# Transposed values for the grouped heads, earlier reciprocals, and modulation sums shared with GpSimd

### Which function is being tuned?

```python
mod_x = (silu(c) @ w_mod + b_mod)                 # 6 * 1024 columns: shift, scale, gate, twice
hx, hc = modulate(rmsnorm(x), sh1x, sc1x), modulate(rmsnorm(ctx), sh1c, sc1c)
# four difference heads: two softmaxes of width 64, values of width 128
o1 = attend(q[..., 0], k[..., 0], dv); o2 = attend(q[..., 1], k[..., 1], dv)
od = rmsnorm(o1 - lam * o2, subln_g) * (1 - lambda_init)
# eight query heads of width 64 that share two key and value heads
og = attend(gq, gk, gv)
x = x + g1x * (concatenate([od, og]) @ w_out)     # 512 keys: 256 of ctx, 256 of x
x = x + g2x * peer(modulate(rmsnorm(x), sh2x, sc2x))
```

### Which lines change?

The grouped units' reciprocals are taken one step earlier, and ScalarE scales the exponentials by them in place (`act_scale`) before they are turned. The value product then has the values as the held operand and `PT` as the moving one, so that its result is already transposed, one head in each half of the partitions; it is copied to `orow` and used by `out_sums` as it is, with no transposes. Products share one bank of `ps`, and `values(m)` waits for the rows of unit m-1. GpSimd sums modulation vectors 1 and 3 and half of 5, as a product and an addition for each part; VectorE sums the rest, in other places. The total of vector 5 adds both halves on TensorE.

```diff
-MODB_EARLY = 21
-MODB_PARTS = (2, 2, 2, 2, 2, 2, 2, 2, 3, 3, 3, 2, 0, 0, 0, 0)
+MODB_EARLY = 11
+MODB_DVE = [(i, k) for i in (0, 2, 4, 5) for k in range(4 if i == 5 else 8)]
+MODB_PARTS = (2, 2, 1, 1, 1, 1, 1, 1, 1, 2, 2, 2, 0, 0, 0, 0)
...
+        def mod_summed(eng, i):
+
+            if i not in (1, 3):
+                eng.wait_ge(mod_sum, (KD, 0, 2 * KD, 0, 3 * KD, 3 * KD + KD // 2)[i])
+            if i in (1, 3, 5):
+                eng.wait_ge(mod_steps_pool, (0, 2 * KD - 1, 0, 4 * KD - 2, 0, 5 * KD - 3)[i])
+
         def mod_part(dve, *parts):
 
             for p in parts:
-                i, k = p // KD, p % KD
-                acc, weight = macc[:, i % 2, :], slot(MODB_SLOT[i])[:, k, :]
+                i, k = MODB_DVE[p]
+                acc, weight = macc[:, 0, :], slot(MODB_SLOT[i])[:, k, :]
                 if k == 0:
                     wait_slot(dve, MODB_SLOT[i])
-                    dve.wait_ge(modcol_done, max(MOD_A, MOD_A + i - 1))
+                    dve.wait_ge(modcol_done, MOD_A + (0, 0, 1, 0, 3, 5)[i])
                     ins = nc.vector.tensor_scalar(acc, weight, sil2[:, k, 0:1], None, ALU.mult)
                 else:
                     ins = nc.vector.scalar_tensor_tensor(acc, weight, sil2[:, k, 0:1], acc, ALU.mult, ALU.add)
                 ins.then_inc(mod_sum, 1)
                 dve.wait_ge(mod_sum, p + 1)
+
+        def mod_part_pool(pool, i, ks, steps):
+
+            acc = macc[:, 1, :]
+            wait_slot(pool, MODB_SLOT[i])
+            pool.wait_ge(modcol_done, MOD_A + i - 1)
+            for k in ks:
+                weight, scale = slot(MODB_SLOT[i])[:, k, :], sil2[:, k, 0:1].broadcast_to([P, 512])
+                if k == ks[0]:
+                    nc.gpsimd.tensor_tensor(acc, weight, scale, ALU.mult).then_inc(mod_steps_pool, 1)
+                else:
+                    nc.gpsimd.tensor_tensor(mterm, weight, scale, ALU.mult).then_inc(mod_steps_pool, 1)
+                    steps += 1
+                    pool.wait_ge(mod_steps_pool, steps)
+                    nc.gpsimd.tensor_tensor(acc, acc, mterm, ALU.add).then_inc(mod_steps_pool, 1)
+                steps += 1
+                pool.wait_ge(mod_steps_pool, steps)
+            return steps
...
+        def act_scale(act, m):
+
+            act.wait_ge(probs_ready, m + 1)
+            for s in range(2):
+                last = nc.scalar.activation(E[:, m % 2, s, :], E[:, m % 2, s, :], ACT.Copy, scale=rz4[:, m % 4, s:s + 1])
+            last.then_inc(scaled, 1)
...
-                for s in range(2):
-                    last = nc.scalar.activation(orow[:, c, t * P + s * HD:t * P + (s + 1) * HD],
-                                                src[:, s * HD:(s + 1) * HD], ACT.Copy, scale=rz4[:, m % 4, s:s + 1])
+                last = nc.scalar.activation(grouped_rows(c)[:, t - DIFF, :], src, ACT.Copy)
...
+            pool.wait_ge(silu_ready, 2)
+            steps = mod_part_pool(pool, 1, range(KD), 0)
+            steps = mod_part_pool(pool, 3, range(KD), steps)
+            mod_part_pool(pool, 5, range(KD // 2, KD), steps)
             pool.wait_ge(first_ids, 1)
...
-                pe.wait_ge(mod_sum, KD * (i + 1))
+                mod_summed(pe, i)
                 if i < 2:
                     nc.tensor.matmul(ps[:, bank, :], ones, macc[:, i % 2, :], start=True, stop=True).then_inc(modcol_done, 1)
                     return
                 for jj in range(4):
-                    last = nc.tensor.matmul(ps[:, bank, 2 * jj:2 * jj + 2], macc[:, i % 2, jj * P:(jj + 1) * P],
-                                            ones[:, 0:2], start=True, stop=True)
+                    for a in range(2) if i == MOD_B - 1 else (i % 2,):
+                        last = nc.tensor.matmul(ps[:, bank, 2 * jj:2 * jj + 2], macc[:, a, jj * P:(jj + 1) * P],
+                                                ones[:, 0:2], start=(a == 0 or i < MOD_B - 1),
+                                                stop=(a == 1 or i < MOD_B - 1))
                 last.then_inc(modcol_done, 1)
...
-                pe.wait_ge(probs_ready, m + 1)
+                pe.wait_ge(*((probs_ready, m + 1) if t < DIFF else (scaled, of_kind(m))))
...
-                if m >= 2:
-                    pe.wait_ge(pv_out, m - 1)
+                if m >= 1:
+                    pe.wait_ge(pv_out, m)
                 at = 256 * (m % 2)
                 if t < DIFF:
                     for kc in range(4):
                         last = nc.tensor.matmul(ps[:, LAST_VALUES if m == 15 else 6, at:at + P], PT[:, m % 2, 0, kc * P:(kc + 1) * P],
                                                 vrow[:, kc, t * P:(t + 1) * P], start=(kc == 0), stop=(kc == 3))
                 else:
-                    for s in range(2):
-                        for kc in range(4):
-                            last = nc.tensor.matmul(ps[:, 6, at + s * HD:at + (s + 1) * HD],
+                    for kc in range(4):
+                        for s in range(2):
+                            last = nc.tensor.matmul(ps[s * HD:(s + 1) * HD, 6, at:at + P],
+                                                    vrow[:, kc, 512 + s * HD:512 + (s + 1) * HD],
                                                     PT[:, m % 2, s, kc * P:(kc + 1) * P],
-                                                    vrow[:, kc, 512 + s * HD:512 + (s + 1) * HD],
-                                                    start=(kc == 0), stop=(kc == 3))
+                                                    start=(kc == 0), stop=(kc == 3), skip_group_check=True)
                 last.then_inc(pv_done, 1)
...
+                c = 1 if bank in (2, 3) else 0
                 for i in steps:
                     k = OUT_ORDER[i]
-                    last = nc.tensor.matmul(ps[:, bank, :], oT[:, k, :], out_weight(n, k), start=(i == 0),
+                    heads = oT[:, k, :] if k < DIFF else grouped_rows(c)[:, k - DIFF, :]
+                    last = nc.tensor.matmul(ps[:, bank, :], heads, out_weight(n, k), start=(i == 0),
...
-                    turned(0, range(4, KD), 7)
                 elif m == 11:
                     pe.wait_ge(rows_ready, 2)
-                    pe.wait_ge(o_out, 1)
+                    pe.wait_ge(mod_out, MOD_A + 5)
                     turned(0, range(4), 7)
                 elif m == 12:
-                    pe.wait_ge(o_out, 2)
+                    pe.wait_ge(o_out, 1)
...
-            turned(1, range(4, KD), 4)
...
+                if m >= 1:
+                    act_pt(act, m - 1)
                 if m >= 2:
                     act_rows(act, m - 2)
-                if m >= 1:
-                    act_pt(act, m - 1)
+                if t >= DIFF:
+                    act_scale(act, m)
                 if m == 8:
                     act.wait_ge(pv_out, 7)
                     nc.scalar.activation(head_sq[0], orow[:, 0, 0:512].rearrange("p (h d) -> p h d", d=P), ACT.Square)\
                         .then_inc(sq_done, 1)
                 elif m == 10:
                     roots(4, 3)
-                elif m == 11:
-                    heads_in(1, range(4, KD), 7)
                 elif m == 12:
...
-            mod_part(dve, 0, 1, 2, 3)
+            mod_part(dve, 0, 1, 2)
             dve.wait_ge(in_used, in_end(0))
             rotated(0, 2, 1)
             in_rest(dve, 7)
-            mod_part(dve, 4, 5)
+            mod_part(dve, 3)
             in_rest(dve, 8)
-            mod_part(dve, 6, 7)
+            mod_part(dve, 4)
             rotated(0, 3, 2)
             in_rest(dve, 9, 10)
-            mod_part(dve, 8, 9, 10)
+            mod_part(dve, 5, 6)
             in_rest(dve, 11)
-            mod_part(dve, 11, 12)
+            mod_part(dve, 7)
...
-            mod_part(dve, *range(13, MODB_EARLY))
+            mod_part(dve, *range(8, MODB_EARLY))
...
-                attn_probs(m)
+                if units()[m][1] < DIFF:
+                    attn_probs(m)
                 if m + 2 < 16:
                     attn_max(m + 2)
+                if m + 1 < 16 and units()[m + 1][1] >= DIFF:
+                    attn_probs(m + 1)
```

More of the change, by code:

```diff
@@ L264, in program @@
         macc = modrow
+        mterm = sb("mterm", [P, 512])[:, :]
         E = area(18, 2, 2, 512)
@@ L375, in program @@
         tile_done, tile_act, tile_dve = sem("tile_done"), sem("tile_act"), sem("tile_dve")
-        sil4_ready, mod_sum = sem("sil4_ready"), sem("mod_sum")
+        sil4_ready, mod_sum, mod_steps_pool = (sem(n) for n in ("sil4_ready", "mod_sum", "mod_steps_pool"))
         a_raw, a_hi, a_lo, a_used = sem("a_raw"), sem("a_hi"), sem("a_lo"), sem("a_used")
@@ L384, in program @@
         pt_done, pt_act, pv_done, pv_out = (sem(n) for n in ("pt_done", "pt_act", "pv_done", "pv_out"))
+        scaled = sem("scaled")
         gd_ready, gb_done, gb_out = sem("gd_ready"), sem("gb_done"), sem("gb_out")
@@ L675, in units, with of_kind, grouped_rows @@
             return [(c, t) for c in range(NC) for t in UNIT_HEADS[c]]
+        def of_kind(m):
```

(26 more changed lines are left out.)

### What did one profiled run look like?

How to read it: one execution, slowest core, us unless ns; L and a number is a source line. 1 busy time by engine, 2 the same in 40 slices (tenths; PEclk the granted TensorE clock), 3 DMA queues, 4 the chain that set the end, 5 groups by cost and what they waited for, 6 DMA issues and landing times.

```text
span 1464.9 us, 16512 instructions
## 1 busy us (share of the span) xinstructions
PE 1320.8 (90%) x5504; PEld 879.2 (60%) x5504; DVE 1109.2 (76%) x2316; ACT 636.5 (43%) x1322; POOL 311.1 (21%) x308
## 2 busy tenths in 40 slices
PE   9998899897897979697987799999999999999998
PEld 3876655453342534253443346678888877788887
DVE  6688857966767776776667677869997577799974
ACT  5344733322222222222222126567776445777752
POOL 0000004344444333344434330001110000011100
PEclk9999999999898989898898899999999999999999
DMA  9624468999999999999999996434445434355540
GB/s 394 268 115 195 158 246 346 415 421 422 419 421 421 422 421 421 420 412 421 418 421 400 417 386 262 172 116 171 174 174 200 160 118 157 115 182 200 193 144 29
DMA packets 50436, 416.31 MB, mean 284 GB/s; under 512 B 5552, under 2 KB 5680, under 8 KB 7088
## 3 DMA queue, kind: packets, MB, share of 16 engines
q0 software_dynamic: 36864, 268.45, 44.3%
q1 hardware_dynamic: 13488, 146.82, 26.2%
HBM read 414.20 MB, written 1.05 MB: 283 GB/s over the span
## 4 chain that ended last, share of the span: by engine, by line
PE 54%; DVE 21%; DMA 15%; issue 5%; ACT 3%; POOL 2%; DVEq 0%; SPq 0%; POOLq 0%; ACTq 0%
PE ps L1510 11%; PE ps L1223 9%; DMA ring<-in_uv,ids 8%; PE ps L1512 6%; DMA arena<-in_uv,ids 5%; PE ps L1302 4%; PE ps L1304 4%; PE ps L1303 4%; DVE ring L2260 4%; DVE arena L2260 2%; DMA ring<-in_b1w 2%; PE ps L1045 2%; PE ps L934 2%; PE ps L936 2%; PE ps L935 2%
## 5 line engine op out<-in xcount | busy, mean ns | idle before, releaser
L1223 PE MATMUL ps<-ring,arena 128*128 128x512 f32 x632 | 297.3, 621 | 53.1 <-ACT arena L1736 53.1
L2260 DVE CUSTOM_DVE_ANT_0 ring<-ring,arena 128x1024 f32<-128x1024 f32 x158 | 190.5, 1223 | 84.9 <-DMA ring<-in_uv,ids 84.2
L1223 PEld LDWEIGHTS ps<-ring,arena 128*128 128x128 f32 x632 | 123.7, 199 | 216.3 <-issue 152.4
L1510 PE MATMUL ps<-hpair,arena_r 128*128 128x512 f32 x704 | 249.0, 399 | 0.0
L617 DVE TENSOR_TENSOR arena_r<-ring,arena_r 128x1024 fp32r<-128x1024 f32 x152 | 185.6, 1224 | 61.3 <-ACT arena_r L602 58.5
L1223 PE MATMUL ps<-arena 128*128 128x512 f32 x392 | 189.2, 628 | 47.3 <-ACT arena L1736 47.1
L819 POOL DMA_INDIRECT ring<-in_uv,ids x158 | 168.5, 1066 | 233.7 <-PE ps L1223 176.3
L1512 PE MATMUL ps<-hpair,arena_r 128*128 128x256 f32 x704 | 198.0, 281 | 0.0
L602 ACT ACTIVATE arena_r<-ring 128x1024 fp32r<-128x1024 f32 x152 | 159.2, 1054 | 60.0 <-PE ps L1304 57.9
L819 POOL DMA_INDIRECT arena<-in_uv,ids x98 | 104.4, 1065 | 353.6 <-issue 240.2
L1223 PEld LDWEIGHTS ps<-arena 128*128 128x128 f32 x392 | 77.9, 202 | 150.2 <-issue 92.9
(11 more groups left out here) (337 smaller groups left out, 2037.5 us busy)
## 6 DMA issues: line engine op xcount, KB each, us to landing
ring<-in_lw SPq DMA_DIRECT2D x39, 2048.0 KB, 7.8
ring<-in_b1w SPq DMA_DIRECT2D x14, 2048.0 KB, 8.7
ring<-in_b1w SPq DMA_DIRECT2D x9, 1024.0 KB, 16.9
ring<-in_lw SPq DMA_DIRECT2D x8, 1024.0 KB, 5.1
wqb<-in_wq SPq DMA_DIRECT2D x4, 1024.0 KB, 9.0
arena<-in_wq SPq DMA_DIRECT2D x3, 1024.0 KB, 13.4
ring<-in_uv,ids POOLq DMA_INDIRECT x158, 16.8
ring<-in_lw SPq DMA_DIRECT2D x2, 1088.0 KB, 10.0
```

Source lines behind the costliest of these rows:

```text
L1223: last = nc.tensor.matmul(ps[:, 4 + 2 * c + b, :], diag[:, k % 4, :], vrows[place(n, k)][:, b * 512:(b + 1) * 512], start=(n == c and k == 0),
L1510: nc.tensor.matmul(ps[:, bank, :].rearrange("p (t n) -> p t n", t=2), high_of(l, p)[:, cols_], hpair[:, :, k, :], start=(k == 0), stop=Fal ...
L2260: V.tensor_tensor_reduce(out=urows[at], in0=urows[at], in1=hrow[:, c, :], scale=1.0, scalar=0.0, op0=ALU.mult, op1=ALU.add, accum_out=dots ...
```

### How fast was the old version?

| what | value |
|---|---|
| median of three runs | 1464.42 us |
| profiled execution, its own time | 1466.92 us |
| its span | 1464.9 us |
| busy over the span: PE, DVE, ACT, POOL | 90%, 76%, 43%, 21% |
| chain that ended last: PE, DVE, DMA | 54%, 21%, 15% |
| 120 to 140 us, busy: PE, DVE, ACT, POOL | 13.85, 16.14, 11.67, 0.00 us |
| 140 to 160 us | 17.84, 16.46, 12.42, 0.00 us |
| 160 to 180 us | 17.63, 17.92, 15.42, 0.00 us |
| 180 to 200 us | 19.83, 8.91, 10.28, 0.00 us |
| in the chain: first scores of attention start | 126.61 us |
| in the chain: maximum that VectorE takes next behind the first unit | 132.03 us |
| in the chain: last stretch of the chunk's output sums ends | 203.66 us |
| granted TensorE clock, 0 to 220 us | 1.00 |
| DMA share of 16 engines, 240 to 340 us | 1.00 to 1.02 |

### What was predicted before the run?

The prediction took ScalarE to limit the grouped row and GpSimd's second sum the first half of attention. Winning 2 us, losing 1 and winning 2 made about 3 us, giving 1461.2 us, range 1455.0 to 1467.0.

### Faster or slower?

New time over old: 1.0113, so slower.

The changed kernel takes 1482.14 us (median of four runs, 1479.84 to 1483.58) against 1464.15 us before (1462.68 to 1464.97): 18.0 us slower by the medians. The ratio of the times is 1.0113, 95% interval 1.0100 to 1.0126; the quotient of the two medians, 1.0123, lies inside it. The profiled execution's own time is 1479.84 us and its span 1478.0 us (before: 1466.92 and 1464.9). It is the fastest of the four, and the profiled execution before is slower than all four of its kernel, so the two profiles lie only 13.1 us apart.

The account below looks back on a forecast made before the run.

Parts of the forecast that it names:

- the 2 us that it counted on in the first half: First half of attention: 2 us won, little ahead of the old schedule because GpSimd's sums set a floor.
- the 2 us in the last units: Last units of attention: 2 us won by the dropped transposes and shorter waits.
- The strongest way to the other side: Attention: GpSimd and VectorE slow each other, TensorE stands at second sum's total, ScalarE adds 2 us; 1468 us, slower chance 0.22.
- The floor that the prediction drew at 158.10 us: First half of attention: GpSimd's second sum, from near 132 us, needs 26 us; its total began at 158.10 us before.
- The value products: TensorE, eight grouped units: 15.2 us falls to 7 if array halves overlap, 1.9 to about 1.0 us a unit.
- ScalarE's two scalings: ScalarE, each grouped unit: two added 512-wide scalings cost 1.2 us, less about 0.3 us for row copies that merge.
- its 4.6: ScalarE's claimed total per grouped unit after the change, about 4.6 us, with scalings, exponentials and copies.
- the 3.5 us that VectorE's lost parts were to bring: VectorE in attention: of ten parts removed there, some five lie between a maximum and the next turn, 3.5 us.
- The grouped row: Units 8 to 11, 18.85 us before: TensorE's gain nearly all lost to ScalarE; 1 us lost counted, perhaps 2.
- Passage to the end: After attention's output sums, about 204 us: expert loads keep DMA engines full, so time won reaches the end whole.

### Why was the prediction wrong?

The prediction was 1461.2 us, faster, with a range of 1455 to 1467; measured were 1482.14 us, 18.0 us slower than before. Three of its steps failed: the sum priced the slowing of VectorE by GpSimd at nothing, it priced nothing ahead of attention, and the 2 us that it counted on in the first half and the 2 us in the last units weren't there even with GpSimd nearly silent.

**The main cause: GpSimd's sums slow VectorE.** The prediction took 20 modulation parts off VectorE at 0.75 us each as a gain, and charged GpSimd's work only with its own length. In the changed kernel VectorE's 24 parts between 60 and 200 us average 1.05 us, up to 1.78, and VectorE's busy time over the kernel is 1110.1 us, before 1109.2. With GpSimd's arithmetic cut to 16 of 512 columns, its waits and all places kept, the parts are back at 0.751 us and the ratio to the kernel before falls from 1.0113 to 1.0039: about 10.8 us of the loss, 13.1 by the medians. Moving the sums alone, with the old attention units, gave the whole loss (1484.29 against 1465.31 us, ratio 1.0126); the new attention units alone gave 1.0011. Of VectorE's instructions, those with an operand in `ps` (PSUM, TensorE's output memory) kept their time (0.69 us). Those with two operands in SBUF took longer where they met a GpSimd instruction: a part up to 1.78 us for 0.75, a subtraction 1.95 for 1.23. So did TENSOR_SCALAR, which has one: the first part of a vector took 1.27 us for 0.48. The Trainium skill, page "SBUF — State Buffer", section "🔬 SBUF: two separate sides", says that VectorE and GpSimd share a pair of ports that one instruction holds as an exclusive lock for its whole length, and that a VectorE instruction in a two-port performance mode competes for it, or one with two SBUF inputs against a GpSimd instruction that reads SBUF. The traces here agree, in both directions: GpSimd's 128x512 addition took 1.30 us and up to 2.16, and where both engines had work, from 75 to 81 us, their instructions ended in turns.

**What was left out: the stretch ahead of attention.** The prediction took attention, from 127 us on, for the place where the change acts, and priced nothing ahead of it. More than half of the late finish arises there: attention starts 8.5 us late. GpSimd's first vector falls on 60 to 83 us, when VectorE prepares the projection weights; and vector 0's last part now stands behind more of that work. The weights' loads are issued in order, and one of them waits for vector 0 until 89.7 us instead of 78.4. The last projection weights stand behind it: they are asked for at 90.1 us instead of 82.0 and land at 102.5 instead of 91.1. With GpSimd nearly silent attention still began at 130.9 us; with vector 0's parts put back in their old places as well, at 126.1 us, and the ratio fell from 1.0039 to 1.0009, 4.4 us for the places (2.7 by the medians, each against the kernel before on its own chip). With the parts put back but GpSimd at work, attention began at 134.3 us and the kernel took 1480.56 us: the places won little as long as VectorE was slowed.

**The strongest way to the other side had the cause, not the path.** It said that GpSimd and VectorE slow each other, that GpSimd's second sum ends at 162 us or later and that TensorE stands at its total, for 1468 us. GpSimd did end at 163.0 us, but that the figure fits is luck: it began at 142.2 us, not at 132, because attention was late, and took 20.8 us for its fifteen instructions, not 26. TensorE asked for this total at 171.86 and never waited for it. What TensorE waited for were VectorE's combined probabilities (5.0 us idle behind L2140) and VectorE's own part of vector 2. The floor that the prediction drew at 158.10 us did not bind.

**The half clock.** The prediction left TensorE's clock out. Before the change it was granted 1.00 up to 220 us. In the changed kernel TensorE stood idle for 5.0 us up to 151.55, and the granted clock went to 0.50, 1.2 of 2.4 GHz, and stayed there until 162:

```profile
148.00:150.00 2.00, 0.00 (x0) 0.00 (x0) 1.89 (x4) 0.10 (x2) 1.84 (x3) 0.71 0.00 0
150.00:152.00 2.00, 0.45 (x2) 0.45 (x3) 1.97 (x2) 0.00 (x0) 1.92 (x2) 0.50 0.00 0
...
158.00:160.00 2.00, 2.00 (x6) 0.50 (x5) 0.33 (x1) 0.00 (x0) 1.92 (x2) 0.50 0.97 410
...
162.00:164.00 2.00, 2.00 (x11) 1.12 (x11) 1.73 (x3) 1.67 (x6) 1.00 (x1) 0.88 0.98 418
```

These are windows of 2 us of the changed kernel: busy time of TensorE is the second figure, the granted clock the third from the end. In the chain a pair of scores took 2.01 us there and 1.06 at full clock, eight transposes 1.90 and 1.04, a total 1.83 and 0.98: 2.7 us on these three alone.

**The value products: the size was right, the worth was not.** A grouped unit's products were to fall from 1.9 to 1.0 us; in the chain they fell from 1.73 to 1.02, 5.7 us over eight units where the prediction had 7. Yet the attention change alone, with the modulation sums as before, took 1467.45 against 1465.31 us (1.0001 to 1.0021): no gain. ScalarE's two scalings cost 1.34 us a unit, priced at 1.2, and they stand between the exponentials and the transposes. (The terms that the prediction writes down for a grouped unit on ScalarE add up to 3.9 us and not to its 4.6; with the row copies, which it leaves out, the rows of the changed kernel give 4.5.) With the attention change alone, from 160 to 180 us ScalarE was busy for 19.44 of 20 us and TensorE for 14.97 (before: 15.42 and 17.63), so TensorE waits longer instead of working longer. In that profiled execution it also met the next output sums with its clock lowered and lost 1.8 us on four of them, 3.3 us on all the pieces from 184.7 to 192.9 us. Beside the slowed VectorE the new units seem to have helped: with the split alone attention lasted 87.2 us, with both changes 83.4; but these are single executions, and the times of the two don't differ beyond their intervals.

**The sum, term by term.** The prediction counted 2 us won in the first half, 1 lost in the row of four grouped units, 2 won in the last units. The stretches run from the first scores to the value products of the eighth unit, from there to those of the twelfth, and on to the end of the output sums:

| profiled execution | first half | grouped row | last units |
|---|---|---|---|
| before | 37.7 | 18.85 | 20.5 |
| attention change alone | 37.5 | 20.5 | 23.1 |
| changed, GpSimd nearly silent, vector 0's parts in their old places | 37.2 | 19.2 | 20.7 |
| changed | 43.5 | 19.2 | 20.7 |

The grouped row lost 0.4 us, and 1.6 with the attention change alone, near the forecast. The two gains failed. With GpSimd nearly silent the first half won 0.6 us, and the 3.5 us that VectorE's lost parts were to bring, as well as the shorter products, are hardly seen; why is open, though the clock was lowered there too from 140 to 144 us, after TensorE had waited 2.6 us. The last units lost 0.2 us: their value product is 0.7 us shorter, but the total of vector 5, which now adds two halves, took 1.88 us in the chain where it took 0.84.

**Passage to the end held, within some 2 us.** The prediction said that a time won before the output sums reaches the end whole, because the expert loads keep the DMA engines full. The sums end 14.8 us late and the span is 13.1 us longer. The DMA engines are full for less than the greater part of the kernel: in both pages they are at nine tenths or more in 17 of the 40 slices behind the start.

By the ratios the 1.13% are made up of 0.74% for GpSimd's arithmetic, 0.30% for the places of vector 0's parts and 0.09% that stays with both taken away, which the intervals hardly tell from nothing. By the medians the same steps are 13.1, 2.7 and 2.2 of 18.0 us. The three are steps in this order and don't add freely: with the parts put back while GpSimd works, 0.07% is won, less than the intervals can tell.

### What carries over to other kernels?

Before work moves from VectorE to GpSimd, list what VectorE runs in the same stretch: float32 instructions with both operands in SBUF paid for it here, and so did TENSOR_SCALAR from SBUF; those that read PSUM didn't. So the helper's work belongs beside the latter or where VectorE idles, which no run here tried. When a sum releases a buffer, look up what its load queue issues next: a load behind it may be the one that the critical path needs, though the sum itself isn't wanted for another 30 us. And a faster step may gain nothing where the next engine is made fuller for it. In these traces the granted clock fell where TensorE waited, which costs on top.

### What did the runs show of the hardware?

- A VectorE modulation part of 128x512 with both tensors in SBUF took 0.75 us alone and up to 1.78 beside GpSimd; the maximum over 128x1024 from PSUM kept 1.22 us; a TENSOR_SCALAR of 128x512 in SBUF took 0.48 us alone and up to 1.27; a one-input TENSOR_SCALAR on 128x2 in SBUF took 0.17 us alone and 0.98 in the worst case, while the reciprocal of the same size kept 0.16 us.
- A GpSimd product or addition of 128x512 float32 took 1.04 to 1.30 us where it met nothing, 2.16 at most.
- Sixteen product records with 64 held columns, alternating between the two halves of the array, took 1.02 us; sixteen of the old form with 128 held columns 1.73 us. The Trainium skill, page "TensorEngine Tiling (Array Packing)", section "Theoretical Speedup", gives up to 2 times for a dimension of at most 64; this case has 1.7 times.
- Of three 2 MB loads issued within 1.3 us, the needed one, the second, took 12.4 us to land. The same load took 9.1 us before, when two were issued 3.6 us apart.
